# Routing temporaries in another buffer, three load slots released by their true last readers, pass tables computed one unit pair earlier: a hybrid attention and mixture-of-experts encoder block

## The chip, the cores and the metric

The kernel runs on one core of one Trainium2 chip. The metric is the device time of one execution in microseconds (us), lower being better; the figure given for a kernel is the median over its runs. The engines are TensorE (PE in the profile; its weight loads are PEld), VectorE (DVE), ScalarE (ACT), GpSimd (POOL) and SyncE (SP). "SPq" and "ACTq" in the profile are the instruction queues of SP and ACT where they issue transfers.

## The reference: what is computed

One encoder layer over 256 tokens of width 1024, all in float32: RMS norm and one input projection; grouped attention with 8 heads beside dilated-window attention with 8 heads; an output projection onto the residual stream; then a mixture of experts and a final RMS norm. The mixture is the part that matters here:

```python
logits = (h @ w_router + b_router)           # 32 experts
top_vals, top_idx = lax.top_k(logits, 4)     # 4 experts per token
gates = jax.nn.softmax(top_vals, axis=-1)
...
g = xb @ w_gate[e] + b_gate[e]               # w_gate, w_up, w_down: 1024 x 1024 per expert
u = xb @ w_up[e] + b_up[e]
act = (clip(u, -7, 7) + 1.0) * (min(g, 7) * sigmoid(1.702 * min(g, 7)))
y = (act @ w_down[e] + b_down[e]) * weight_of_token
```

The weights of the 32 experts are 32 x 12 MB, and every expert's are read.

## The kernel before

**Passes.** Routing is sorted into passes. A pass takes up to 32 token slots of one expert: TensorE gathers the tokens (L831), multiplies by gate and up weights (`gates_and_ups`, L886), turns rows (L915, L922), multiplies by the down weights (`downs`, L902) and adds the weighted result into four PSUM banks that hold the residual (`spread`, L932). An expert with more than 32 tokens takes several passes over the same weights.

**Units and places.** Weights come in loads ("units") of 1 MB, 12 per expert: u = 0 to 7 alternate gate and up (two of them are a unit pair), u = 8 to 11 are down. This text numbers the loads n = 12 e + u, from 0 to 383. Load n goes into place n mod 22. Places 0 to 14 and 16 to 20 are slots of the SBUF tensor `ring`, place 15 is the front of `wout_a`, and place 21 is `acc`. Before the experts begin, the same memory serves attention and routing: `wr` (router weights), `vv` and `part2` lie in place 18; `hT` in place 19; `qT_b`, `kT` and, before the change, the routing temporaries (`lg`, `left`, `sel`, `ew`, `ex`, `wt`, `rk`, `rkc`, `lgT`) in place 20; `acc` in place 21 holds the residual stream.

**The order of the loads** is written out by hand in SP's program, and SP waits in order: what stands behind a waiting load waits too. Loads 0 to 12 follow the places of the input projection. Loads 13 to 21 each wait for a semaphore that tells that the old content has been read (L418 on). Then SP waits for `tab_ready` and, from load 22 = PLACES on, reads from the table `tab` how many passes the previous user's expert has, and waits until `unit_used` of that unit has counted so many (L439). Behind load 25 it also loads the final gain (`fgain`, 512 KB).

**Semaphores the change touches.** `lgT_done` is raised by TensorE behind the last router matmul (L803), which is the last reader of `wr` and `hT`. `logits_done` is raised four small matmuls later (L809). `sq_done` counts ACT's sums of squares; its eighth (L508, with `kT` as scratch output) is the last use of `kT`. `r_step` counts VectorE's routing steps; `R_PSUM` is the last of them (L1226), `R_PICK` the copy of the turned routes (L1216). `residual_done` is raised by ACT behind each of two copies of `acc` into PSUM (L602).

**Pass tables.** `picks()` (L851 to L857) is a handful of small matmuls that select each pass's start and gate columns; it stands inside the first call of `gates_and_ups`. VectorE then writes `tab` (L1219, raises `tab_ready`) and `base`, `slot_p`, `gate_p` (L1221 to L1226). SP, ACT, VectorE and TensorE all read `tab` before they go on to later passes.

Of the kernel before, what the change touches and what calls it, by code (L numbers as in the profile page):

```python
# [25 lines left out]
SEQ = 256  # L26
D = 1024
TC = SEQ // P
# [8 lines left out]
E = 32  # L37
# [68 lines left out]
R_PSUM = 22  # L106
# [39 lines left out]
def encoder_kernel(nc, x, attn_norm, w_in, q_norm, k_norm, out_norm_a, out_norm_b, w_out,  # L146
                   ffn_norm, w_router, b_router, w_gate, b_gate, w_up, b_up, w_down, b_down,
                   final_norm, consts, out):
    with ExitStack() as ctx:
# [3 lines left out]
        def sem(name):  # L153
            return ctx.enter_context(nc.semaphore(name))
# [7 lines left out]
        def in_place(u, at, *dims):  # L162
# [65 lines left out]
        q_flat = qT_a[:, :, :].rearrange("p k s -> p (k s)")  # L228
        q_flat_b = qT_b.rearrange("p k s -> p (k s)")
# [1 line left out]
        rT = wo_flat[0:E, 5440:5440 + 2 * SEQ].rearrange("e (j s) -> e j s", j=2)  # L231

        lg, left, sel, ew, ex, wt, rk, rkc = (
            q_flat_b[:, i * TC * E:(i + 1) * TC * E].rearrange("p (c e) -> p c e", c=TC) for i in range(8))
        lgT = q_flat_b[:, 8 * TC * E:8 * TC * E + SEQ]


        def temp(n, size):
# [50 lines left out]
        def unit(e, u):  # L289
            return place((e * UNITS + u) % PLACES)  # L290

        def w_in_unit(u):
            return place(4 + u)
# [15 lines left out]
        sq_done = sem("sq_done")  # L309
# [28 lines left out]
        oproj_done = sem("oproj_done")  # L338
# [5 lines left out]
        lgT_done, lgT_ready = sem("lgT_done"), sem("lgT_ready")  # L344
        logits_done = sem("logits_done")
        counts_done = sem("counts_done")
        r_step = sem("r_step")
# [36 lines left out]
        def load_unit(sp, e, u):  # L384


            w, k = w_by_unit[u]
            sp.dma_start(unit(e, u).rearrange("p (k n) -> p k n", k=2),  # L388
                         w[0, e, k * P:(k + 2) * P, :].rearrange("(p k) n -> p k n", p=P)).then_inc(unit_in[u], 16)


        @block.sync
        def _(sp):
            sp.dma_start(cst[:, 0:P], consts[:, 0:P]).then_inc(ident_in, 16)
            for c in range(TC):
                sp.dma_start(acc[:, c, :], x[0, c * P:(c + 1) * P, :]).then_inc(x_in[c], 16)
            for _, col, width, u0 in PROJ:
                rows = UNIT // width
                for j in range(KC // rows):
                    sp.dma_start(  # L400
                        w_in_unit(u0 + j).rearrange("p (k n) -> p k n", n=width),
                        w_in[0, j * rows * P:(j + 1) * rows * P, col:col + width]
                        .rearrange("(k p) n -> p k n", p=P)).then_inc(proj_in[u0 + j], 16)
                if u0 == 0:
                    sp.dma_start(cst[:, P:], consts[:, P:]).then_inc(cst_in, 16)
            for i in range(4):
                sp.dma_start(wout_a[:, 2 * i:2 * i + 2, :] if i < 3 else wout_b,
                             w_out[0, 2 * i * P:2 * (i + 1) * P, :]
                             .rearrange("(k p) n -> p k n", p=P)).then_inc(wout_in[i], 16)
            for u in range(4):  # L410
                load_unit(sp, 0, u)
            for g, (_, _, width, u0) in enumerate(PROJ):
                sp.wait_ge(proj_done, 2 * g + 2)
                for j in range(KC * width // UNIT):
                    e, u = divmod(4 + u0 + j, UNITS)
                    if e:
                        sp.wait_ge(unit_in[u], 16 * e)
                    load_unit(sp, e, u)  # L418

            for n, (done, value) in enumerate(((qk_turned, 7), (qk_turned, 7), (oproj_done, 4), (pv_done, len(PAIRS)),  # L420
                                               (oproj_done, 8), (logits_done, 1), (logits_done, 1), (r_step, R_PSUM),
                                               (residual_done, TC))):
                e, u = divmod(13 + n, UNITS)
                sp.wait_ge(done, value)
                if done is residual_done:
                    sp.wait_ge(xs_done, TC)
                sp.wait_ge(unit_in[u], 16 * e)
                load_unit(sp, e, u)
            sp.wait_ge(tab_ready, 1)

            freed, upto = -1, None
            for n in range(PLACES, E * UNITS):
                e, u = divmod(n, UNITS)
                e_before, u_before = divmod(n - PLACES, UNITS)
                if e_before > freed:
                    freed = e_before
                    upto = sp.value_load(tab[0:1, freed + 1:freed + 2], min_val=1, max_val=MAX_PASSES)
                sp.wait_ge(unit_in[u], 16 * e)
                sp.wait_ge(unit_used[u_before], upto)  # L439
                load_unit(sp, e, u)  # L440
                if n == PLACES + 3:
                    sp.wait_ge(biases_done, 1)
                    sp.dma_start(fgain, final_norm.rearrange("(a d) -> a d", a=1).broadcast_to([P, D])).then_inc(fgain_in, 16)
            for c in range(TC):
                sp.wait_ge(fin_ready, c + 1)
                sp.dma_start(out[0, c * P:(c + 1) * P, :], xs[:, c, :]).then_inc(out_stored, 16)
            sp.wait_ge(out_stored, 16 * TC)
# [193 lines left out]
        def _(pe):  # L641
# [28 lines left out]
            def project(i):  # L670

                _, _, width, u0 = PROJ[i // 2]
                c, rows = i % 2, UNIT // width

                if i == 3:
                    pe.wait_ge(gains_ready, 1)
                if i == 6:
                    pe.wait_ge(v_ready, 4)
                if i == 8:
                    pe.wait_ge(rope_ready, 5)  # L680
                if i == 9:
                    pe.wait_ge(rope_ready, 6)
                    pe.wait_ge(qkT_ready, 4)
                for k in range(KC):
                    if c == 0:
                        pe.wait_ge(proj_in[u0 + k // rows], 16)
                    if i == 0:
                        pe.wait_ge(hT_ready, k // 2 + 1)
                    last = pe.matmul(banks[PROJ_BANK[i]][:, 0:width], hT[:, k, c * P:(c + 1) * P],  # L689
                                     w_in_unit(u0 + k // rows)[:, (k % rows) * width:(k % rows + 1) * width],  # L690
                                     start=(k == 0), stop=(k == KC - 1))
                last.then_inc(proj_done, 1)
# [155 lines left out]
            def picks():  # L848

                pe.wait_ge(r_step, R_PICK)  # L850
                pe.matmul(banks[3][0:1, 0:1], ones[0:1, 0:1], ones[0:1, 0:1], start=True, stop=True)  # L851
                pe.matmul(banks[3][0:1, 1:1 + E], cum[:, 0:1], ident[0:E, 0:E], start=True, stop=True)
                pe.matmul(banks[3][:, 128:128 + TABLE], ones[0:E, :], ohz[:, :], start=True, stop=True)
                for c in range(TC):
                    for j in range(2):
                        at = 192 + (2 * j + c) * TABLE
                        last = pe.matmul(banks[3][:, at:at + TABLE], rT[:, j, c * P:(c + 1) * P], oh[:, :],  # L857
                                         start=True, stop=True)
                last.then_inc(picks_done, 1)
# [12 lines left out]
            def gates_and_ups(e, first=False):  # L872

                for j in range(4):
                    if first and j == 2:
                        picks()
                    for u in (2 * j, 2 * j + 1):
                        pe.wait_ge(unit_in[u], 16 * e + 16)
                    for kk in range(2):
                        k = 2 * j + kk  # L880
                        x_k = xT[:, kk * P + j * SLOTS:kk * P + (j + 1) * SLOTS]
                        for side in range(2):
                            for half in range(2):
                                at = kk * F + half * 512
                                q = 2 * side + half
                                last = pe.matmul(banks[ROWS_BANK][q * SLOTS:(q + 1) * SLOTS, :], x_k,  # L886
                                                 unit(e, 2 * j + side)[:, at:at + 512],
                                                 start=(k == 0), stop=(k == KC - 1))
                            if kk == 1:
                                last.then_inc(unit_used[2 * j + side], 1)  # L890
# [407 lines left out]
```

## Time and profile before

| | us |
|---|---|
| median of 3 runs | 1094.63 (1093.97 to 1096.03) |
| the profiled execution | 1093.28 |
| its span in the profile | 1091.5 |
| TensorE busy | 909.8 |
| ScalarE busy | 283.4 |
| VectorE busy | 226.6 |

The profiled execution took 1093.28 us, of which the span that the profile shows is 1091.5 us; 1.8 us lie around it. Busy times overlap, and a busy TensorE is not a TensorE at its peak. The transfers of SP's queue moved 419.80 MB of the 421.21 MB in all, at a mean of 386 GB/s.

### The profile page before, as it was taken

To read this page: it belongs to the slowest core of one execution; us is meant where nothing else is said; L and a number is where in the kernel's file an instruction comes from. 1 tells how busy PE (TensorE), PEld (TensorE's weight loads), DVE (VectorE), ACT (ScalarE), POOL (GpSimd) and SP (SyncE) were. 2 spreads that over 40 slices of the span, in tenths; PEclk is the share of its full clock that TensorE was granted. 3 is DMA by queue.
4 is the path that set the end of the run, shared out by engine and by line. 5 is a ranking of instruction groups with operands and counts; after the bars stand their busy time and mean duration, and the time that the engine had idled before them with its cause. 6 is when DMAs were issued, how large, how long until landed. Compare 5 with 4: busy or idle time off the path is not lost.

```text
span 1091.5 us, 17265 instructions
## 1 busy us (share of the span) xinstructions
PE 909.8 (83%) x6801; PEld 362.0 (33%) x6801; DVE 226.6 (21%) x670; ACT 283.4 (26%) x456; POOL 14.3 (1%) x36
## 2 busy tenths in 40 slices
PE   7999999999995996666579999999788665656996
PEld 4556643333331332121123333333223121111332
DVE  3245432122220221111112211222112110101221
ACT  1223233233230331111113332332213111101332
POOL 1200000000000000000000000000000000000000
PEclk9999989999997998888889999999989878888999
DMA  9963239999999999999999999999999999999995
GB/s 321 410 272 154 87 121 371 422 421 421 421 421 421 422 421 420 421 421 422 421 421 422 421 421 421 421 420 421 422 422 420 421 421 422 421 421 421 421 421 227
DMA packets 64384, 421.21 MB, mean 386 GB/s; under 512 B 8012, under 2 KB 9192, under 8 KB 15176
## 3 DMA queue, kind: packets, MB, share of 16 engines
q1 hardware_dynamic: 62656, 419.80, 93.3%
q10 hardware_dynamic: 1672, 0.62, 0.2%
q8 instruction: 40, 0.66, 0.2%
q14 instruction: 16, 0.13, 0.0%
HBM read 419.35 MB, written 1.05 MB: 385 GB/s over the span
## 4 chain that ended last, share of the span: by engine, by line
DMA 37%; PE 33%; SPq 21%; ACT 4%; DVE 2%; issue 2%; DVEq 0%; ACTq 0%; POOL 0%
SPq L388 21%; DMA ring<-w_up 20%; DMA ring<-w_down 12%; PE bank L886 11%; PE bank L902 7%; PE bank L689 4%; DMA wout_a<-w_down 2%; DMA wout_a<-w_up 2%; ACT L624 2%; PE sums L689 2%; PE bank L831 2%; PE bank L755 1%; PE sums L755 1%; PE bank L718 1%; PE bank L741 1%
## 5 line engine op out<-in xcount | busy, mean ns | idle before, releaser
L886 PE MATMUL bank<-ring,wout_a 128*32 128x512 f32 x2792 | 397.3, 663 | 136.8 <-DMA ring<-w_up 113.3
L886 PEld LDWEIGHTS bank<-ring,wout_a 128*32 128x32 f32 x2792 | 115.1, 117 | 403.3 <-issue 402.5
L902 PE MATMUL bank<-ring,wout_a 128*32 128x512 f32 x1424 | 168.4, 600 | 21.9 <-DVE wout_a L1259 14.1
L1247 DVE TENSOR_TENSOR wout_a<-bank,qT_a 128x512 f32<-128x512 f32 x48 | 33.2, 692 | 702.7 <-PE bank L915 702.7
L621 ACT ACTIVATE wout_a<-bank 128x512 f32<-128x512 f32 x48 | 28.7, 597 | 432.0 <-PE bank L886 432.0
L932 PE MATMUL sums<-wout_a 64*128 64x512 f32 x384 | 95.4, 615 | 0.8 <-ACT wout_a L628 0.8
L902 PEld LDWEIGHTS bank<-ring,wout_a 128*32 128x32 f32 x1424 | 48.1, 110 | 108.6 <-issue 60.2
L628 ACT ACTIVATE wout_a<-bank 128x512 f32<-128x512 f32 x48 | 28.7, 597 | 194.9 <-PE bank L902 194.9
L621 ACT ACT_TABLE_LOAD x48 | 61.6, 1283 | 9.8 <-DVE tab L1219 9.0
L624 ACT ACT_TABLE_LOAD x48 | 61.6, 1283 | 0.9
L831 PE MATMUL bank<-xs,wout_a 128*32 128x256 f32 x784 | 55.4, 397 | 0.7 <-DVE wout_a L1181 0.7
L886 PE MATMUL bank<-acc,wout_a 128*32 128x512 f32 x168 | 45.7, 671 | 0.0
L831 PEld LDWEIGHTS bank<-xs,wout_a 128*32 128x32 f32 x784 | 31.6, 118 | 39.8 <-issue 33.8
L932 PEld LDWEIGHTS sums<-wout_a 64*128 64x128 f32 x384 | 33.1, 186 | 32.1 <-issue 32.1
L689 PE MATMUL bank<-ring 128*128 128x512 f32 x96 | 42.3, 595 | 0.0
L915 PE MATMUL bank<-cst,wout_a 128*128 128x128 f32 x192 | 30.3, 280 | 0.0
L886 PE MATMUL bank<-wout_a 128*32 128x512 f32 x112 | 29.9, 660 | 0.0
L1238 DVE TENSOR_SCALAR wout_a<-cst,slot_p,gate_p 128x128 f32<-128x128 f32 x96 | 28.7, 342 | 0.0
L626 ACT ACTIVATE wout_a<-bank 128x256 f32<-128x256 f32 x48 | 18.4, 383 | 37.3 <-PE bank L922 37.3
L915 PEld LDWEIGHTS bank<-cst,wout_a 128*128 128x128 f32 x192 | 20.1, 140 | 20.1 <-issue 19.7
L689 PEld LDWEIGHTS bank<-ring 128*128 128x128 f32 x96 | 17.9, 190 | 20.9 <-issue 20.9
L1256 DVE TENSOR_TENSOR wout_a<-wout_a 128x256 f32<-128x256 f32 x48 | 20.4, 425 | 20.3 <-ACT wout_a L624 20.3
(183 smaller groups left out, 561.0 us busy)
## 6 DMA issues: line engine op xcount, KB each, us to landing
ring<-w_gate SPq DMA_DIRECT2D x128, 1024.0 KB, 26.6
ring<-w_down SPq DMA_DIRECT2D x117, 1024.0 KB, 26.2
ring<-w_up SPq DMA_DIRECT2D x105, 1024.0 KB, 26.9
acc<-w_up SPq DMA_DIRECT2D x12, 1024.0 KB, 26.7
wout_a<-w_up SPq DMA_DIRECT2D x11, 1024.0 KB, 28.0
ring<-w_in SPq DMA_DIRECT2D x9, 1024.0 KB, 14.3
wout_a<-w_down SPq DMA_DIRECT2D x6, 1024.0 KB, 26.4
acc<-w_down SPq DMA_DIRECT2D x5, 1024.0 KB, 26.5
```

The source lines that it names most:

```text
L388: sp.dma_start(unit(e, u).rearrange("p (k n) -> p k n", k=2), w[0, e, k * P:(k + 2) * P, :].rearrange("(p k) n -> p k n", p=P)).then_inc(u ...
L621: act.activation(in_twos_out(gurow), in_twos(banks[ROWS_BANK][:, :]), ACT.Copy).then_inc(gurow_ready, 1)
L624: act.activation(sg, g_part, ACT.Sigmoid, scale=ALPHA).then_inc(sig_ready, 1)
L628: act.activation(yrows, banks[Y_BANK][:, :], ACT.Copy).then_inc(yrows_ready, 1)
L689: last = pe.matmul(banks[PROJ_BANK[i]][:, 0:width], hT[:, k, c * P:(c + 1) * P], w_in_unit(u0 + k // rows)[:, (k % rows) * width:(k % rows ...
L831: last = pe.matmul(banks[X_BANK][q * SLOTS:(q + 1) * SLOTS, 0:256], S[:, c, :], xs[:, c, q * 256:(q + 1) * 256], start=(c == 0), stop=(c = ...
L886: last = pe.matmul(banks[ROWS_BANK][q * SLOTS:(q + 1) * SLOTS, :], x_k, unit(e, 2 * j + side)[:, at:at + 512], start=(k == 0), stop=(k == ...
L902: last = pe.matmul(banks[Y_BANK][q * SLOTS:(q + 1) * SLOTS, :], act_t[:, act_at(k):act_at(k) + SLOTS], unit(e, u)[:, at:at + 512], start=( ...
L915: last = pe.transpose(banks[TURNED_BANK][:, m * P:(m + 1) * P], gurow[:, m * P:(m + 1) * P], ident)
L932: out_of = pe.matmul(banks[SUM_BANK[2 * c + half]], GT[rows, c * P:(c + 1) * P], yrows[rows, :], start=False, stop=last, skip_group_check= ...
L1238: last = dve.tensor_scalar(G[:, c, :], iota_four, slot_p[:, c, bass.ds(p, 1)], gate_p[:, c, bass.ds(p, 1)], ALU.is_equal, ALU.mult)
L1247: dve.tensor_tensor(gu.rearrange("p (b s) -> p b s", s=SLOTS), banks[TURNED_BANK][:, :].rearrange("p (b s) -> p b s", s=SLOTS), bias_e[:, ...
```

## The change

Three edits. The nine routing temporaries move from `qT_b` (place 20) to the back of `qT_a`, a tensor outside all places. Loads 18 and 19 wait for `lgT_done` instead of `logits_done`, and load 20 waits for the eighth `sq_done` instead of `r_step` at `R_PSUM`. In the first pass `picks()` stands behind the first unit pair of `gates_and_ups` instead of behind the second.

```diff
-            q_flat_b[:, i * TC * E:(i + 1) * TC * E].rearrange("p (c e) -> p c e", c=TC) for i in range(8))
-        lgT = q_flat_b[:, 8 * TC * E:8 * TC * E + SEQ]
+            q_flat[:, (8 + i) * TC * E:(9 + i) * TC * E].rearrange("p (c e) -> p c e", c=TC) for i in range(8))
+        lgT = q_flat[:, 16 * TC * E:16 * TC * E + SEQ]
...
             for n, (done, value) in enumerate(((qk_turned, 7), (qk_turned, 7), (oproj_done, 4), (pv_done, len(PAIRS)),
-                                               (oproj_done, 8), (logits_done, 1), (logits_done, 1), (r_step, R_PSUM),
+                                               (oproj_done, 8), (lgT_done, 1), (lgT_done, 1), (sq_done, 8),
                                                (residual_done, TC))):
...
                 for j in range(4):
-                    if first and j == 2:
+                    if first and j == 1:
                         picks()
```

## Rows read from the trace of the kernel before

**Rows 1.** The page's part 2: GB/s moved in 40 equal slices of the span.

```profile
GB/s 321 410 272 154 87 121 371 422 421 421 421 421 421 422 421 420 421 421 422 421 421 422 421 421 421 421 420 421 422 422 420 421 421 422 421 421 421 421 421 227
```

**Rows 2.** Busy time by stretch (us from the start); last: PEclk, DMA share, GB/s.

```profile
150.00:157.00 7.00, 6.01 (x51) 4.46 (x51) 2.66 (x18) 3.72 (x7) 0.00 (x0) 0.73 0.87 318
157.00:165.00 8.00, 8.00 (x62) 3.07 (x64) 2.93 (x11) 0.00 (x0) 0.00 (x0) 0.81 0.00 0
165.00:168.00 3.00, 3.00 (x38) 1.04 (x32) 0.92 (x5) 1.67 (x2) 0.00 (x0) 1.00 0.65 186
168.00:178.00 10.00, 9.70 (x52) 3.83 (x48) 3.36 (x10) 2.68 (x5) 0.00 (x0) 0.83 1.02 427
...
240.00:340.00 100.00, 92.12 (x800) 34.30 (x796) 19.62 (x60) 31.53 (x44) 0.00 (x0) 0.98 1.01 421
```

**Rows 3.** The timeline of SP's queue (start us, us, what): its load issues.

```profile
149.25 0.33 SPq L388 DMA_DIRECT2D ring<-w_gate  x1
...
165.05 0.33 SPq L388 DMA_DIRECT2D ring<-w_down  x1
165.48 0.83 SPq L388 DMA_DIRECT2D acc<-w_down  x1
167.24 0.81 SPq L388 DMA_DIRECT2D ring<-w_down  x2
...
207.38 21.18 SPq L388 DMA_DIRECT2D ring<-w_down  x3
...
227.75 0.80 SPq L388 DMA_DIRECT2D ring<-w_down  x2
```

**Rows 4.** From issue to landing, of the loads issued at 165.05, 167.24, 207.38, 227.75.

```profile
DMA to landing us min/median/max: 5.5/5.5/5.5
...
DMA to landing us min/median/max: 8.3/8.3/8.3
...
DMA to landing us min/median/max: 27.6/27.6/27.6
...
DMA to landing us min/median/max: 9.7/9.7/9.7
```

**Rows 5.** The timeline of all engines from 145 to 168 us.

```profile
145.67 0.19 ACT L508 ACTIVATION_READ_ACCUMULATOR ring<-acc 128x1 f32 x1
...
146.62 1.38 PE L803 MATMUL bank<-ring 128*32 128x256 f32 x16
...
151.68 1.00 ACT L602 ACTIVATE sums<-acc 128x1024 f32<-128x1024 f32 x1
...
157.74 4.77 PE L886 MATMUL bank<-ring,wout_a 128*32 128x512 f32 x32
...
158.62 0.68 DVE L1216 COPY wout_a<-bank 32x512 f32<-32x512 f32 x1
...
162.44 0.18 PE L851 MATMUL bank<-cst 1*1 1x1 f32 x2
...
163.88 3.64 PE L886 MATMUL bank<-ring,wout_a 128*32 128x512 f32 x32
164.06 0.18 DVE L1219 CAST tab<-bank 1x33 int32<-1x33 f32 x1 [4.76 <-PE bank L857]
...
164.73 0.29 DVE L1226 COPY gate_p<-bank 128x128 f32<-128x128 f32 x1
```

**Rows 6.** The timeline of TensorE: starts of passes; in brackets its idle time and what ended it.

```profile
193.38 5.36 PE L886 MATMUL bank<-ring,wout_a 128*32 128x512 f32 x48
...
211.01 7.05 PE L886 MATMUL bank<-ring,wout_a 128*32 128x512 f32 x64
...
225.75 7.08 PE L886 MATMUL bank<-ring,wout_a 128*32 128x512 f32 x64
```

**Rows 7.** TensorE's waits from 300 to 352 us: total us, times, longest.

```profile
PE bank L886 <- DMA ring<-w_up: 9.3, 3, 4.0
```

**Rows 8.** The transfer of the down biases, ACT's queue: KB and us to landing.

```profile
bg<-b_down ACTq DMA_DIRECT2D x1, 128.0 KB, 5.6
```

## The prediction

> **What bounds the kernel now.** I read the page's slices of the span first. They show two regimes: the transfer rate falls to 87 and 121 GB/s in the fifth and sixth slice, and from the eighth on it stands at 420 to 422 GB/s until the last [rows 1]. So from about 190 us on the sixteen transfer engines are the bound, and nothing that TensorE does later can help; the stretches bear it out, 421 GB/s with a transfer share of 1.01 over a hundred microseconds [rows 2]. At that rate one load of 1 MB (1048576 bytes) takes 1048576 / 421000 = 2.49 us. The end is then: the time at which the saturated stream starts, plus the loads still to come times 2.49 us, plus a tail that doesn't change. A change can gain in two ways only: more loads done before the stream starts, or an earlier start. It loses if the stream runs dry later.
>
> The stretches around 160 us show where the stream starts. From 157 to 165 nothing is transferred at all (0 GB/s), from 165 to 168 it is 186 GB/s, and from 168 it is full [rows 2]. SP's queue tells why. Load 18 went out at 149.25, and load 19 right behind it. Load 20 went out only at 165.05, load 21 at 165.48, then load 22 and 23 at 167.24 [rows 3]. Load 20 waited for VectorE's last routing step, which ended at 164.73 + 0.29 = 165.02 [rows 5]. Load 21, whose own condition was met at 151.68 + 1.00 = 152.68 [rows 5], stood behind it in the same queue.
>
> **The change part by part.**
>
> *Loads 18 and 19, released by the router matmul.* It ends at 146.62 + 1.38 = 148.0 [rows 5], so load 18 goes out at about 148.05 instead of 149.25 [rows 3]. By itself this is worth nothing: both loads lie ahead of an idle stretch of at least 8 us [rows 2], and they are not the first to be needed. If that idle stretch were gone, it would be worth up to 1.2 us.
>
> *Load 20, released by the eighth sum of squares.* That sum was read out at 145.67 + 0.19 = 145.86 [rows 5], before the loads ahead of it are free, so load 20 follows load 19 at about 149 instead of at 165.05. *Load 21* is no longer behind it and goes out at its own condition, about 152.7. Four loads from about 149.6 take 4 x 2.49 = 10 us and are through by about 160. So two loads, 20 and 21, move out of the saturated stream into an idle stretch: 2 x 2.49 = 4.98 us. Who else uses the engines then? The down biases, 128 KB, from ACT's queue: 5.6 us to landing with loads 18 and 19 in flight [rows 8]. They are needed behind the first pass's gate matmuls, after 163.88 + 3.64 = 167.5 [rows 5]; even if they came last behind all four loads (160) there are 7 us of cover. Cost nothing.
>
> *The temporaries in another tensor.* The same instructions on the same shapes, only at other addresses of the same memory. Nothing added, nothing moved in time. Their cost or gain is nothing.
>
> *The pass tables behind the first unit pair.* Before, the first two pairs (32 matmuls) ran from 157.74 to about 162.4, and the picks began at 162.44 [rows 5]. 32 matmuls at the full clock take 3.4 us from start to start (3.64 with the last one's own length) [rows 5], so the second pair took 1.7 us and the first pair ended at about 160.7. The picks start there: 1.75 us earlier. They must wait for the turned routes, ready at 158.62 + 0.68 = 159.30 [rows 5], 1.4 us before; so no new wait. TensorE's own total is unchanged, the picks have only changed places with a pair. The table `tab` was written at 164.06 + 0.18 = 164.24 and is now written at about 162.5. SP then needs what it needed before between the end of issue 21 and issue 22: 165.48 + 0.83 = 166.31 to 167.24, or 0.93 us [rows 3]. So load 22 goes out at about 163.5. Its place, that of unit 0, has been free since 160.7. Loads 24, 26 and 28 need the second, third and fourth pair, free at about 163.9, 165.6 and 167.3, which is faster than the 2 x 2.49 us that two loads take. The other engines that read the tables get them 1.75 us sooner and still wait for TensorE: no gain there.
>
> **Sum of the lead, in two ways.** By what moves: 4.98 us for two loads less, plus an earlier first load of the stream, 165.05 (load 20 before) against 163.5 (load 22 now), 1.55 us; together 6.5 us. By landings: load 22 landed at 167.24 + 8.3 = 175.5; now it is issued on an empty queue, as load 20 was, and should take that one's 5.5 us, landing at 169.0; the lead is 6.5 us [rows 3, 4].
>
> By the fit in the Trainium skill (DMA: Bandwidth & Descriptors, "Anatomy of one DMA", given there for another issue path) a lone megabyte would take about 2.0 + 2.4 = 4.4 us, and the lead would be 7.6 us; the trace has 5.5 us, and that is what the sum uses.
>
> **Does the lead last?** The next place where the stream could run dry is where SP waits for a place. Load 45 went out at 207.38, then SP stood still for nearly 18 us, and load 46 went out at 227.75 [rows 3], because its place is free only when the last pass of expert 2, begun at 225.75 [rows 6], is through its first pair. Load 45 landed at 207.38 + 27.6 = 235.0 and load 46 at 227.75 + 9.7 = 237.45, 2.5 us behind it [rows 3, 4]: the queue had not run dry, but a load on an empty queue would have landed at 227.75 + 5.5 = 233.3, so the reserve was only 4.2 us. A lead of 6.5 eats it up unless TensorE comes earlier too. It does: its pass that began at 193.38 took 17.63 us to the next start, while the one behind it took 14.74 (225.75 - 211.01) [rows 6]; the 2.9 us between were waits for loads, which now arrive 6.5 us sooner. So load 46 is issued at 227.75 - 2.9 = 224.85 and could land at 230.35; the stream wants it at 237.45 - 6.5 = 230.95. It is in time, by 0.6 us. I take 0.1 us of loss for engines that run out at different moments. From 300 to 352 TensorE waited 9.3 us for loads [rows 7], more than any lead that is left to catch up, so from there on both run as before, only earlier.
>
> So the gain is 6.4 us. The profiled execution would come to 1093.28 - 6.4 = 1086.9; the median of the runs stands 1.35 us above the profiled one, and I forecast 1094.63 - 6.4 = 1088.2 us.
>
> **Bounds.** The start of the picks: if the whole first pair ran at 2.4 GHz it would end at 157.74 + 1.7 = 159.45, and the lead grows by 1.25 us to 7.7, if TensorE follows; if it ran wholly at 1.2 GHz it would end at 161.1, with picks of twice their 1.45 us, and the table would come at about 164.4: a lead of 4.6. I take 160.7, since the same work precedes the rise. Load 46: from no loss to 2.3 us (TensorE gets none of its 2.9 us back; 233.25 against 230.95), a gain of 4.2. I take the first end, because the waits are removed by arithmetic. The moved temporaries and the busier memory side: no row shows an engine slowed by a transfer beside it (the pass pitch of 14.74 stands in the saturated stretch), so 0 on both sides.
>
> **Rivals.**
>
> 1. *The lead is given back in part at load 46.* For it: the reserve is only 0.6 us. TensorE must win back its 2.9 us, and whatever makes its first passes later by x costs x - 0.6. Without any recovery the gain is 4.2 us: 1090.4. Chance 0.15 for a gain of 2.2 to 5.4.
>
> 2. *TensorE's clock.* The granted clock was 0.73 and 0.81 in the two stretches around 157 and 1.00 from 165 to 168 [rows 2]; it is either 1.2 or 2.4 GHz, and the rise came in the first pair, just where the small picks now stand. If they keep it at 1.2 GHz through the other three pairs, 48 matmuls cost 3 x 1.7 = 5.1 us more and the picks 1.45. TensorE is 6.5 us late, load 46 goes out at 231.4 and lands at 236.9 instead of 237.45. The gain is 0.6 us: 1094.0. Against it: before, the picks ran at the full clock and the next pairs too. Chance 0.09, with all gains within 2.2 us either way. The Trainium skill (TensorE: Matmul & The Clock Gate, "What's actually happening") says that the clock's default is the lower one and recent activity sets it; nearly idle small matmuls set earlier would speak for this rival.
>
> 3. *The changed order is a wait (slower).* The picks wait for the turned routes with only one pair as cover. If those came later than 160.7, TensorE would stand still for the difference, and with it the pairs, the first down products and load 46. The place is the start of the picks; the margin is 1.4 us; beyond it each microsecond delays TensorE by one, and the stream only when load 46 is late. It is slower than before when load 46 lands after 237.45, that is when TensorE is 7.1 us later than forecast, so the routes would have to come 8.5 us after 159.30. Coming 12 us late, they would make TensorE 10.6 us late and give 1094.63 + 10.6 - 7.1 = 1098.1. Against it: all rows of the routing lie before, and none is touched. Chance 0.04, with the other ways to be slower.
>
> 4. *The release does nothing*: loads 20 and 21 are hidden anyway. It would need a stream that doesn't start at 165 but is filled already; the eight microseconds at 0 GB/s exclude it. It is counted in rival 2's share.
>
> **How the numbers follow.** Forecast (gain 5.4 to 7.8): 0.72, of its own range 1087.0 to 1089.2. Rival 1: 0.15. Rivals 2 and 4: 0.09. Rival 3: 0.04. The range has to leave out no more than 2 in 10: it takes the forecast and most of rival 1, from a gain of 7.8 to one of 3.2: 1086.8 to 1091.4. 0.2% of the time is 2.2 us, about what this measurement can tell from no change. Faster: 0.72 + 0.15 = 0.87. Within: 0.09. Slower: 0.04.
>
> **What would show each step.** In the profile after: loads 18, 19 and 20 issued between 148 and 150 and load 21 near 152.7; the stretch from 150 to 157 near 420 GB/s and transfers until about 160; `tab` written near 162.5, load 22 issued near 163.5 and landed near 169; loads 45 and 46 landing near 228.5 and 231; the pass that began at 193.38 as short as the others; the final span near 1085. I am wrong if TensorE's first passes begin later, if the rate drops between 225 and 231, or if the first pair and the picks run at another clock.

## The result: 6.3 to 6.6 us faster

| | before | changed |
|---|---|---|
| median, us (8 runs each) | 1093.24 (1092.70 to 1096.03) | 1086.95 (1086.53 to 1090.02) |
| profiled execution, us | 1093.28 | 1086.84 |
| its span, us | 1091.5 | 1085.0 |

The ratio is 0.994, with a 95% interval of 0.9931 to 0.995: 6.6 us, from 5.5 to 7.5. The difference of the medians is 6.29 us, that of the two spans 6.5 us. The eight runs of before include the three that the prediction started from; the other five were faster, and the median fell from 1094.63 to 1093.24. That matters below.

The changed kernel's transfer rate by slices of the span, against [rows 1]:

```profile
GB/s 321 409 279 155 88 199 385 422 419 421 421 421 421 421 421 421 421 421 420 421 422 421 420 422 421 422 420 422 422 420 421 422 420 421 422 420 422 421 420 220
```

Only the sixth and seventh slices have gained more than 10 GB/s, 121 to 199 and 371 to 385. Everything behind them is the same stream, started earlier. Finer, against [rows 2] (stretch; busy time and instructions of PE, PEld, DVE, ACT, POOL; granted clock, transfer share, GB/s):

```profile
150.00:157.00 7.00, 6.01 (x50) 4.29 (x49) 2.69 (x16) 3.61 (x7) 0.00 (x0) 0.69 1.00 380
157.00:160.00 3.00, 3.00 (x18) 0.59 (x16) 1.72 (x7) 0.00 (x0) 0.00 (x0) 0.58 1.02 423
160.00:163.00 3.00, 3.00 (x30) 1.73 (x30) 0.89 (x4) 0.01 (x1) 0.00 (x0) 1.00 0.04 16
163.00:165.00 2.00, 2.00 (x24) 0.65 (x20) 0.90 (x4) 1.28 (x1) 0.00 (x0) 1.00 0.50 106
165.00:168.00 3.00, 3.00 (x37) 1.06 (x30) 0.00 (x0) 0.61 (x2) 0.00 (x0) 1.00 1.00 410
```

From 150 to 157 the transfers ran at 380 GB/s with a share of 1.00, not at the nearly 420 that the prediction gave as a sign. Their engines are busy until 160, all but idle to 163 (16 GB/s), and full from 165. Before, nothing moved from 157 to 165. SP's queue says why, against [rows 3]:

```profile
147.64 0.33 SPq L388 DMA_DIRECT2D ring<-w_gate  x1
148.06 0.38 SPq L388 DMA_DIRECT2D ring<-w_up  x1
148.54 0.38 SPq L388 DMA_DIRECT2D ring<-w_down  x1
152.30 0.33 SPq L388 DMA_DIRECT2D acc<-w_down  x1
...
162.95 0.81 SPq L388 DMA_DIRECT2D ring<-w_down  x2
...
198.23 27.01 SPq L388 DMA_DIRECT2D ring<-w_down  x4
...
224.44 0.80 SPq L388 DMA_DIRECT2D ring<-w_down  x2
```

These are loads 18, 19, 20 and 21, then 22 with 23, and at the end load 46, issued at 224.44 instead of 227.75. The work between, against [rows 5]:

```profile
146.22 1.38 PE L803 MATMUL bank<-ring 128*32 128x256 f32 x16
...
157.33 3.00 PE L886 MATMUL bank<-ring,wout_a 128*32 128x512 f32 x16
...
158.21 0.68 DVE L1216 COPY wout_a<-bank 32x512 f32<-32x512 f32 x1
...
160.25 0.18 PE L851 MATMUL bank<-cst 1*1 1x1 f32 x2
...
161.88 0.18 DVE L1219 CAST tab<-bank 1x33 int32<-1x33 f32 x1 [2.99 <-PE bank L857]
```

The routes were copied at 158.89, the picks began at 160.25, and `tab` was written at 162.06 instead of 164.24. In this execution everything ahead of the change stands 0.4 us earlier too (the router matmul at 146.22 against 146.62), so of the spans' 6.5 us some 6.1 belong to the change. TensorE's passes, against [rows 6]:

```profile
192.92 7.08 PE L886 MATMUL bank<-ring,wout_a 128*32 128x512 f32 x64
...
207.68 7.08 PE L886 MATMUL bank<-ring,wout_a 128*32 128x512 f32 x64
...
222.45 7.08 PE L886 MATMUL bank<-ring,wout_a 128*32 128x512 f32 x64
```

The pass that began at 193.38 and took 17.6 us to the next one now takes 14.76. The waits of 2.9 us are gone. From issue to landing, loads 22 and 46, against [rows 4]:

```profile
DMA to landing us min/median/max: 5.3/5.3/5.3
...
DMA to landing us min/median/max: 6.1/7.1/8.1
```

Load 22 landed at 162.95 + 5.3 = 168.25 (175.5 before). Of the second row, which is for loads 46 and 47, the smaller value is load 46's: it landed at 224.44 + 6.1 = 230.54 (237.45 before). Before, it took 9.7 us because load 45 was still 7 us from landing; now the queue had almost run out.

### The profile page after: what moved, and what is told of

Same layout as the page of the kernel before. It is cut to its first block, busy times and chain, and to the rows that moved or that the text cites. A ratio compares the mean times of both kernels' runs of the same rounds, so it can differ in the third digit from the quotient of the medians.

```text
span 1085.0 us, 17265 instructions
## 1 busy us (share of the span) xinstructions
PE 912.4 (84%) x6801; PEld 365.9 (34%) x6801; DVE 226.7 (21%) x670; ACT 283.5 (26%) x456; POOL 14.3 (1%) x36
## 4 chain that ended last, share of the span: by engine, by line
PE 41%; DMA 30%; SPq 19%; ACT 5%; DVE 3%; issue 2%; DVEq 0%; ACTq 0%; POOL 0%
DMA ring<-w_up 25%; SPq L388 19%; PE bank L886 16%; PE bank L902 9%; PE bank L689 4%; ACT L624 3%; DMA ring<-w_down 3%; DMA wout_a<-w_up 2%; PE bank L831 2%; PE sums L689 2%; PE bank L755 1%; PE sums L755 1%; DVE wout_a L1256 1%; DVE wout_a L1259 1%; ACT wout_a L624 1%
## 5 line engine op out<-in xcount | busy, mean ns | idle before, releaser
L886 PEld LDWEIGHTS bank<-ring,wout_a 128*32 128x32 f32 x2792 | 116.6, 117 | 396.4 <-issue 394.2
L902 PEld LDWEIGHTS bank<-ring,wout_a 128*32 128x32 f32 x1424 | 48.9, 110 | 104.2 <-issue 63.9
L886 PE MATMUL bank<-acc,wout_a 128*32 128x512 f32 x168 | 42.2, 626 | 0.0
L886 PE MATMUL bank<-wout_a 128*32 128x512 f32 x112 | 33.2, 723 | 0.0
```

The lines of the kernel that those rows point to most:

```text
L902: last = pe.matmul(banks[Y_BANK][q * SLOTS:(q + 1) * SLOTS, :], act_t[:, act_at(k):act_at(k) + SLOTS], unit(e, u)[:, at:at + 512], start=( ...
```

## The experiments

Each kernel is told by its difference from the kernel before or from the changed one. Ratios are to the kernel before, run beside it on the same chip. Two readings of every profile carry the study, and this table has them for all kernels (us): when load 46 landed, and what is left of the span behind that.

| kernel | load 22 landed | load 46 issued | load 46 landed | span | rest |
|---|---|---|---|---|---|
| before | 175.5 | 227.75 | 237.45 | 1091.5 | 854.0 |
| before, again | 175.0 | 227.78 | 237.5 | 1091.9 | 854.4 |
| before, TensorE late | 177.8 | 230.61 | 239.2 | 1093.4 | 854.2 |
| picks alone | 174.9 | 226.55 | 236.25 | 1090.4 | 854.1 |
| releases alone | 170.6 | 224.39 | 233.5 | 1087.1 | 853.6 |
| changed | 168.25 | 224.44 | 230.5 | 1085.0 | 854.5 |
| changed, again | 170.8 | 226.73 | 233.0 | 1086.9 | 853.9 |
| without 18 and 19 | 168.3 | 224.39 | 230.5 | 1084.6 | 854.1 |
| picks ahead of all pairs | 171.7 | 229.99 | 237.1 | 1090.2 | 853.1 |
| changed, TensorE late | 170.6 | 230.87 | 235.7 | 1089.6 | 853.9 |
| biases later | 168.9 | 221.66 | 231.4 | 1085.3 | 853.9 |
| early table | 165.9 | 223.50 | 229.2 | 1082.9 | 853.7 |
| early table, late picks | 167.9 | 225.36 | 230.7 | 1084.8 | 854.1 |
| early table, biases later | 164.7 | 220.33 | 227.7 | 1081.9 | 854.2 |

The last column is 853.1 to 854.5 in fourteen profiles of twelve different kernels, while the span runs from 1081.9 to 1093.4. So what a kernel does to the time, it has done by the landing of load 46, to within 1.4 us; differences below that can't be read from this column.

The ratios of different experiments are not all taken against the same runs of before. The median of before was 1093.24 beside the changed kernel, 1095.57 beside experiments 1 to 4, 1094.12 beside 5 to 8, 1094.18 beside 9 to 11, and 1094.21 beside 12; these last four sets ran on four different chips. Kernels of one set are compared best.

**1. The releases alone.** The picks go back behind the second pair.

```diff
-                    if first and j == 1:
+                    if first and j == 2:
```

> The changed kernel with the picks back behind the second unit pair, so only the moved temporaries and the three releases. Theory (loads taken out of the saturated stream, plus an earlier first load of it): loads 20 and 21 move into the idle stretch (4.98 us); tab is written at about 164.2 as before, load 22 issued at about 165.2 and landed 5.4 us later at 170.6, against 175.5 before: 4.9 us faster than before, ratio about 0.9955. Rival (the releases do nothing by themselves, the gain comes from the earlier tables): within 0.5 us of before.

Measured: ratio 0.9953 (0.9936 to 0.997), 5.1 us (3.3 to 7.0); the profiled spans differ by 4.4. Load 22 landed at 170.6, to the tenth as expected. The rival is out: most of the gain is here.

**2. The picks alone.** The kernel before with the opposite edit (`j == 2` becomes `j == 1`).

> The kernel before with the picks alone moved behind the first unit pair. Theory: tab and the last routing step come 1.75 to 2.2 us earlier, load 20 goes out at about 163.0 instead of 165.05, and everything behind it follows: 1.7 to 2.1 us faster than before, ratio about 0.9983. The two parts, this and the releases, add up to the whole change. Rival (the earlier tables serve only where load 20 is already out of the way): no difference.

Measured: ratio 0.9968 (0.9956 to 0.9979), 3.5 us, more than the 1.7 to 2.1 expected. The profile shows load 20 issued at 163.47 instead of 165.05 and load 46 landed 1.2 us earlier, its span 1.1 us shorter. So the picks alone do help, against the rival, by 1.1 us in the profile and 3.5 by the ratio. Why the ratio shows more stays open; single executions of one kernel differ by as much (experiment 8). The two parts by their ratios, 5.1 + 3.5 = 8.6 us, exceed the whole's 6.6, which was measured beside other runs of before. In the set of these two, experiment 3 stands in for the whole change with 7.8 us (6.2 to 9.4). So the parts add up within the noise, and no closer than that is shown.

**3. Without the earlier release of loads 18 and 19.**

```diff
-   (oproj_done, 8), (lgT_done, 1), (lgT_done, 1), (sq_done, 8),
+   (oproj_done, 8), (logits_done, 1), (logits_done, 1), (sq_done, 8),
```

> The changed kernel with loads 18 and 19 waiting for logits_done again; load 20 keeps its new release. Theory: loads 18 to 20 go out at about 149 instead of 147.6, still far ahead of the end of the idle stretch, so the same time as the changed kernel, about 6.3 us faster than before (ratio 0.994), within 0.3 us of it. Rival (the earlier release matters): 1.2 us of the gain are lost.

Measured: ratio 0.9929 (0.9914 to 0.9943); median 1086.55 against the changed kernel's 1086.95. Loads 18 to 20 were issued at 148.71 to 150.24, 1.1 to 1.7 us later, and load 22 landed at 168.3 and load 46 at 230.5, as in the changed kernel. This release is worth nothing that can be seen, and the rival is out.

**4. The picks ahead of all pairs** (`j == 1` becomes `j == 0` in the changed kernel).

> The changed kernel with the picks ahead of the first unit pair. They then wait for the turned routes (158.9), so TensorE stands still for about 1.6 us, and the tables come 0.7 to 1.3 us earlier than in the changed kernel. Theory (the lead is capped where load 46 waits for the place that the last pass of expert 2 frees): load 22 goes out up to 1.3 us earlier, but load 46 is issued about 1.6 us later and lands near 231.3 to 232 instead of 230.5, so 0.8 to 1.5 us slower than the changed kernel, 4.8 to 5.5 us faster than before (ratio 0.9950 to 0.9956). Rival (only the start of the stream counts): 1 us faster than the changed kernel (ratio 0.993).

Measured: ratio 0.9958 (0.9944 to 0.9972), 4.6 us. That is 2 us less gain than the changed kernel's ratio, and beside experiment 3, in the same set, the median is 4.0 us higher (1090.57 against 1086.55). The sign is the theory's, the size is larger than its 0.8 to 1.5 us, and the path is partly another. The routes came at 160.6, the picks waited for them (1.64 us idle), and the granted clock stayed at its lower level until 168. The table `tab` was written at 163.7, 1.6 us later than in the changed kernel, and this execution was already 1.7 us later where VectorE first writes turned tokens (158.37 against 156.65). Load 22 went out only at 167.03: behind `tab`, SP waited up to 2.5 us for the place that the first unit pair frees, and all four pairs took 9.48 us at the lower clock. TensorE was 5.6 us late (its pass at 198.47), load 46 went out at 229.99, and the rate had fallen to 176 GB/s from 230 to 232. The prediction's second and third rivals describe such a clock and such a wait: they are mechanisms of this kernel, one edit away. How much each of the two costs here was not separated.

**5 and 6. TensorE made late, before and after the change.** The same lines in both kernels:

```diff
+                if first:
+                    keep_busy(14, ROWS_BANK)
                 turn_gates(p)
```

> The kernel before, with 14 extra 128 x 128 matmuls (identity, into a scratch bank) in TensorE's first pass, behind the down biases: TensorE's passes begin about 4 us later (up to 8 if they run at 1.2 GHz). Theory (load 46 has a reserve, and TensorE's 2.9 us of waits for loads between 193 and 211 are another): of 4 us, 2.9 are taken up by the waits and the rest by the reserve of 4.2 us, so the time is that of before, within 1 us (ratio 0.9995 to 1.001). Rival (TensorE's first passes are on the path that sets the end): 4 us slower, ratio 1.0037.

> The changed kernel with the same 14 extra matmuls in TensorE's first pass. Theory: here the waits are gone and the reserve at load 46 is under 1 us, so about 3.4 of the 4 us are lost (more if the extra matmuls run at 1.2 GHz): load 46 is issued near 228.4 instead of 224.44, lands near 233.8 to 234.5, and the kernel is only 2.5 to 3.5 us faster than before (ratio 0.9968 to 0.9977). Rival (a lead, once won, is kept): still 6.3 us faster, ratio 0.994.

The extra work is this row, and it is the same in both kernels but for its start:

```profile
174.19 3.39 PE L655 MATMUL bank<-cst 128*128 128x128 f32 x28
```

The pass that began at 193.38 before and at 192.92 after the change now began at 199.09 and 199.34. Less what each execution was already late at VectorE's first write of turned tokens (1.5 and 2.0 us), TensorE was 4.2 and 4.4 us later there.

Measured: before, ratio 1.0006 (0.9997 to 1.0015), a loss of 0.7 us that may be anything from nothing to 1.6; after, 0.9977 (0.9968 to 0.9986), so that 2.5 us of gain are left. The changed kernel run again in the same set (experiment 8) gained 6.8. So about 4 us of lateness cost at most 1.6 us in one kernel and 4.3 us in the other. Both rivals are out. The profiles show a smaller loss: against experiment 8, whose execution was as late at the turned tokens (158.75 and 158.65), load 46 went out 4.1 us later and landed 2.6 us later, and the span is 2.7 us longer. The stretches of the late changed kernel show the place (columns as in [rows 2]):

```profile
226.00:228.00 2.00, 2.00 (x24) 0.66 (x19) 0.58 (x3) 0.00 (x0) 0.00 (x0) 1.00 0.99 414
228.00:230.00 2.00, 2.00 (x24) 0.79 (x20) 0.00 (x0) 0.84 (x2) 0.00 (x0) 1.00 0.19 78
230.00:232.00 2.00, 2.00 (x24) 0.75 (x20) 0.00 (x0) 1.04 (x1) 0.00 (x0) 1.00 0.15 16
232.00:234.00 2.00, 2.00 (x24) 0.67 (x19) 0.00 (x0) 0.00 (x0) 0.00 (x0) 1.00 0.77 315
```

The stream ran dry at 228 and waited for load 46, which SP issued here:

```profile
230.87 0.81 SPq L388 DMA_DIRECT2D ring<-w_down  x2
```

The kernel before, made late by the same work, stayed full in the same two stretches:

```profile
228.00:230.00 2.00, 2.00 (x24) 0.72 (x20) 0.00 (x0) 1.10 (x2) 0.00 (x0) 1.00 1.05 438
230.00:232.00 2.00, 2.00 (x24) 0.69 (x20) 0.00 (x0) 0.78 (x1) 0.00 (x0) 1.00 0.99 410
```

**7. The table made on its own, earlier.** Two of the picks' matmuls move ahead of the first pair.

```diff
+            pe.wait_ge(r_step, R_WT + 1)
+            pe.matmul(banks[2][0:1, 128:129], ones[0:1, 0:1], ones[0:1, 0:1], start=True, stop=True)
+            pe.matmul(banks[2][0:1, 129:129 + E], cum[:, 0:1], ident[0:E, 0:E], start=True, stop=True)\
+              .then_inc(ends_turned, 1)
...
+            dve.wait_ge(ends_turned, 1)
+            dve.tensor_copy(tab[:, :], banks[2][0:1, 128:129 + E]).then_inc(tab_ready, 1)
             dve.wait_ge(turned_done, 1)
```

> The changed kernel, with the two matmuls that make tab taken out of the picks and set ahead of the first unit pair (their input is ready there), in another PSUM bank, and VectorE's write of tab ahead of its copy of the turned routes. tab is written near 158.5, so load 22 waits only for the first unit pair and goes out near 160.3 instead of 162.95, with hardly any idle stretch of the transfer engines left. Theory (cap at load 46): TensorE is no earlier, so load 46 is issued at 224.4 as in the changed kernel and lands no earlier than 229.8; the gain over the changed kernel is 0 to 0.8 us (ratio to before 0.9932 to 0.994). Rival (only the start of the stream counts): 2.6 us faster than the changed kernel, ratio 0.9916.

Measured: median 1084.88, ratio 0.9921 (0.9908 to 0.9935), 8.6 us faster than before and about 2 us faster than the changed kernel (1087.28 in the same set). My 0 to 0.8 us is a miss, and the rival's 2.6 us is nearer. The runs' times alone would favour the rival; the profile doesn't, for the stream did run dry:

```profile
224.00:226.00 2.00, 2.00 (x24) 0.79 (x20) 0.00 (x0) 0.00 (x0) 0.00 (x0) 1.00 0.82 254
```

Load 22 landed 2.35 us earlier than in the changed kernel's first profile and load 46 only 1.3 us earlier. But load 46 was issued at 223.50, not at 224.4. I had taken TensorE's time from the changed kernel's profile, where the first pass's down products ran slowly:

```profile
173.03 5.34 PE L902 MATMUL bank<-ring,wout_a 128*32 128x512 f32 x32 [0.30 <-issue]
```

With the early table the same 32 matmuls ran at the full clock (same columns; they stand at another line number there):

```profile
173.62 3.64 PE L901 MATMUL bank<-ring,wout_a 128*32 128x512 f32 x32 [0.30 <-issue]
```

These 1.7 us are enough for the earlier issue. That the early table brought the full clock is not shown, because the kernel before has both values, in its first profile and in that of experiment 12:

```profile
173.49 5.34 PE L902 MATMUL bank<-ring,wout_a 128*32 128x512 f32 x32 [0.30 <-issue]
```

```profile
173.45 3.64 PE L902 MATMUL bank<-ring,wout_a 128*32 128x512 f32 x32 [0.30 <-issue]
```

The cap is real, as experiments 5 and 6 show; what I missed is how far it moves with the clock from one execution to the next. How much of the 2 us belongs to the edit stays open.

**8. The changed kernel once more.**

> The changed kernel again, on the chip of these runs, as their common reference: 6.3 us faster than before, ratio 0.994.

Measured: median 1087.28, ratio 0.9938 (0.9926 to 0.9951). Its profiled execution took 1088.70 us, 1.9 more than the first one of the same kernel. VectorE's first write of turned tokens shows where they part, here:

```profile
158.75 0.42 DVE L1203 TENSOR_TENSOR wout_a<-bank,gains 128x256 f32<-128x256 f32 x1 [1.93 <-PE bank L869]
```

and in the first profile of the changed kernel:

```profile
156.65 0.42 DVE L1203 TENSOR_TENSOR wout_a<-bank,gains 128x256 f32<-128x256 f32 x1 [1.92 <-PE bank L869]
```

The 2.1 us arose ahead of this write; behind it the spans agree within 0.2 us (1086.9 - 158.75 = 928.15, and 1085.0 - 156.65 = 928.35). The stretches of the two say what happened, the slower execution first:

```profile
150.00:153.00 3.00, 3.00 (x21) 2.96 (x21) 1.18 (x10) 2.31 (x4) 0.00 (x0) 0.80 0.96 399
...
159.00:162.00 3.00, 3.00 (x18) 0.61 (x17) 1.81 (x7) 0.00 (x0) 0.00 (x0) 0.50 0.57 235
```

```profile
150.00:153.00 3.00, 2.75 (x26) 2.58 (x25) 0.81 (x6) 3.00 (x6) 0.00 (x0) 0.95 1.00 410
...
159.00:162.00 3.00, 3.00 (x30) 1.67 (x26) 0.12 (x2) 0.00 (x0) 0.00 (x0) 0.91 0.38 158
```

TensorE's clock fell earlier (0.80 against 0.95) and rose later (0.50 against 0.91): routing ran for longer at 1.2 GHz. That is 1.3 of the 2.1 us, for the router matmul had already begun 0.8 us later (147.01 against 146.22). The 0.8 us come from a second fall of the clock ahead of routing, in the output projection, here in the slower execution and then in the first profile:

```profile
129.17 3.02 PE L755 MATMUL sums<-wout_a,ring 128*128 128x512 f32 x4
```

```profile
129.42 1.98 PE L755 MATMUL sums<-wout_a,ring 128*128 128x512 f32 x4 [0.35 <-DVE ring L990]
```

The slower execution was 0.3 us ahead there. It ran at 0.50 from 128 to 130 and 0.67 to 132, the other at 1.00.

**9. The down biases out of the first pass.**

```diff
-                if first:
-                    down_biases()
-                else:
+                if not first:
                     spread(p)
...
+                if e == 7:
+                    down_biases()
```

> The changed kernel with the eight matmuls of the down biases (3.7 us) taken out of TensorE's first pass and set ahead of the passes of expert 7, where TensorE waits for loads. TensorE's first pass ends about 1.5 us earlier, so load 46 is issued at about 222.9 instead of 224.44, and the stream's own pace then sets its landing. Theory (in the changed kernel the reserve at load 46 is nearly used up, but the start of the stream still sets the time): 0 to 0.6 us faster than the changed kernel, and much less spread over the runs than its 2 to 3 us, if TensorE's lateness makes that spread (ratio to before 0.9935 to 0.994). Rival (the cap at load 46 already costs the changed kernel its whole TensorE time): 1.5 us faster.

Measured: ratio 0.9942 (0.9925 to 0.9959), the same as the changed kernel. Load 46 was issued at 221.66 and landed 9.7 us later, at 231.4: with nearly 3 us more of reserve it landed 0.9 us later than in the changed kernel's first profile, whose load 22 had also landed 0.7 us earlier. So in the changed kernel the start of the stream sets the time, and the rival is out. TensorE won more than the 1.5 us expected, because the down products behind the removed biases ran in 3.64 us here and not in 5.34. The spread was not smaller (1086.40 to 1091.12), which speaks against TensorE's lateness at load 46 as its source.

**10. Early table and biases later.** The diffs of 7 and 9 together.

> The early table (as in the run with the early table) together with the down biases ahead of expert 7. With the early table alone load 46 was issued at 223.5 and the rate fell to 254 GB/s from 224 to 226: the stream had run dry. Theory (cap at load 46): TensorE now comes about 1.5 us earlier, load 46 is issued at about 222.0 and lands near 228, so this is 0.8 to 1.3 us faster than the early table alone, about 9.5 us faster than before (ratio 0.991 to 0.9918), with a span of load 46's landing plus 854 us. Rival (the early table's gain was whole already): the same time as with the early table alone, ratio 0.9921.

Measured: median 1085.23 (1083.66 to 1087.05), ratio 0.9919 (0.9903 to 0.9934). In the profile the dry patch is gone:

```profile
224.00:226.00 2.00, 2.00 (x32) 0.87 (x24) 0.00 (x0) 0.50 (x1) 0.00 (x0) 1.00 1.01 422
```

and the span is the shortest of all, 1081.9, though 0.9 us of that arose ahead of VectorE's first write of turned tokens (the write of turned tokens stood at 156.21 against 157.14 with the early table alone). The medians and ratios don't tell it from the early table alone, so the 0.8 to 1.3 us expected are not shown, and the rival stands. The early table is the version that beats both kernels; for the biases' place neither a gain nor a cost was measured.

**11. Early table, picks back behind the second pair.** The diffs of 7 and 1 together.

> The early table with the picks back behind the second unit pair. Theory: SP needs only tab, so with tab made on its own the place of the picks is without effect: the same time as with the early table alone (ratio about 0.992, within 0.5 us). Rival (the other pass tables, read by VectorE, matter too): 1.7 us slower than that.

Measured: ratio 0.9927 (0.9913 to 0.994), median 1086.65. The median is 1.8 us above experiment 7's, as the rival has it; the ratio differs by 0.0006, and its interval holds both expectations. The profile favours the theory: its write of turned tokens stood 1.8 us later (158.94 against 157.14), and behind it the spans agree (925.86 and 925.76). But this is one profile of each, and experiment 12 shows that the write is an uncertain mark, by 1.2 us. It stays open.

**12. The kernel before against itself.**

> The kernel before against itself, for the level and the spread. Theory (what differs between executions of one kernel lies ahead of TensorE's first pass, in how long the clock stays at 1.2 GHz during routing; behind it nothing differs): ratio 1.000, and the span counted from VectorE's first write of turned tokens (L1203; 157.06 in the profile before) is 934.4 us within 0.3 us, wherever that write stands, between 156.2 and 159. Rival (the spread is made later, in the saturated stream): that write stands at 157 again and the rest differs by the 1 to 3 us that single executions differ.

Measured: ratio 1.0008 (0.9998 to 1.0018). The write of turned tokens stood at 156.28, and the rest was 935.6, not 934.4 within 0.3. Neither theory nor rival: the clock was still 0.70 from 159 to 162 (0.82 in the first profile), so part of the lost time lay in the first unit pairs, behind my mark. Counted from the landing of load 46 the two agree within 0.4 us (854.0, 854.4). So for both kernels that were profiled twice the difference was made ahead of that landing. The clock is not all of it: the router matmul of this execution began 1.5 us earlier than in the first profile (145.12 against 146.62), with a granted clock of 1.00 in both up to there. What made that difference stays open.

## Why the prediction was right or wrong

**The bound, and the two regimes: right.** The gain lies in two slices, and the stream behind them is unchanged.

**Loads 20 and 21 into the idle stretch: right.** They were issued at 148.54 and 152.30 and the transfers ended at 160. Experiment 1 bears the term out: 5.1 us (3.3 to 7.0), and 4.4 in the spans, where 4.98 were reckoned. **Loads 18 and 19: right**, worth nothing (experiment 3).

**Picks earlier by 1.75 us: right.** They began 2.2 us earlier and `tab` came 2.2 us earlier, of which 0.4 is this execution's own earlier start; 1.8 are left. No new wait arose: the routes had been ready for 1.36 us.

**The lead of 6.5 us: right, a little small.** Load 22 landed 7.3 us earlier, 6.9 without the common 0.4; forecast at 163.5 + 5.5, measured at 162.95 + 5.3. The Trainium skill's fit (DMA: Bandwidth & Descriptors, "Anatomy of one DMA"), made for another issue path, gives an estimate of 4.4 us for a lone megabyte; load 22 on an empty queue took 4.7 to 5.6 us here, so the trace's row was the better guide.

**The reserve at load 46: right.** The waits of 2.9 us vanished, load 46 was issued at 224.44 (forecast 224.85) and landed at 230.54 (230.95). A small loss showed, 397 GB/s from 226 to 228 where 421 is the rule. Experiments 5 and 6 are the test of this step: about 4 us of lateness cost 0.7 us before (1.6 at most), and 4.3 us after.

**The level: wrong, and with it the range.** This is the step that failed: the term of 1.35 us by which, in the prediction's words, "the median of the runs stands 1.35 us above the profiled one". The gain of 6.4 us was taken off 1094.63 for that reason. In the eight runs the term measured nothing: their median is 1093.24, and the profiled execution took 1093.28. So 1088.2 was 1.25 us too high. The range's low end of 1086.8 was meant as a gain of 7.8 us, but taken off 1093.24 it is one of only 6.4. The changed kernel's median of 1086.95 lies just above it; the gain of the paired ratio, 6.6 us, puts the time at about 1086.7, just below. (The same working also gives 1087.0 as the time for a gain of 7.8, where 1094.63 - 7.8 is 1086.8.)

Three runs with a spread of 2.1 us cannot fix a level to 1 us, and the range had no term for it. Eight runs don't fix it either: the later sets, with 11 to 23 runs of before on four chips, have medians of 1094.12 to 1095.57, beside which 1094.63 is no outlier. What spreads the runs was traced in part to a resource that the prediction looked at and only used for a rival, TensorE's clock: two falls of it moved one kernel's profile by about 2 us (experiment 8).

Taken from the profiled execution, 1086.9 would have been met by 1086.84. That closeness is partly luck: both executions had come to about the same point ahead of the first pass (157.06 and 156.65), and the next profile of the changed kernel took 1088.70.

**The rivals.** The lead was not given back at load 46, the clock was 1.00 from 160 to 168, behind the start of the picks, and the picks waited for nothing. But experiment 4 has the second and third of them together.

## What to carry to other kernels

Where a stream saturates the transfer engines to the end, count the loads that are done before it starts and the microsecond at which it starts, and then look for the next place where its queue waits for a slot: the reserve there decides how much of a lead is kept, and it is read as the landing of the load that waits minus its issue minus the time on an empty queue. A hand-written queue in order is worth a look for a satisfied load behind an unsatisfied one; here one late release held back two. And a forecast of time needs a level and a spread of its own, apart from the gain.

## What the runs showed of the hardware that was not expected

TensorE's granted clock was 0.50 to 0.60 from 153 to 156 in all fourteen profiles, while the engine was counted busy for 2.26 to 2.70 of those 3 us with the small matmuls of routing, and it rose again only in the first unit pair or behind it. The moment of both differs from execution to execution: at 159 to 162 it was 0.50, 0.70, 0.82 and 0.91 in two profiles each of the kernel before and the changed one, whose TensorE work is the same up to the end of the first unit pair. The Trainium skill (TensorE: Matmul & The Clock Gate, "What's actually happening") has the lower clock as the default and activity as what lifts it; these profiles show the lower level between stretches of heavy work, with few gaps.

Two more such places show in some executions and not in others. From 128 to 130 us the clock was 0.50 to 0.54 in five profiles (experiments 4, 5, 6, 8 and 11) and 1.00 in the other nine, with TensorE busy for 1.35 of the 2 us before. In these five VectorE's first write of turned tokens stood at 158.4 to 158.9, in the nine others at 156.2 to 157.2. And 32 down products at about 173 us took 5.34 or 3.64 us, both in the same kernel. Every kernel here has a spread of 2 to 5 us over its runs; that the clock makes the most of it is likely, but only the profiled executions can show it, and in the kernel before 1.5 us arose at a clock of 1.00 (experiment 12).

A load of 1 MB on an empty queue landed 4.7 to 5.6 us after its issue (load 22, ten profiles), one at the end of a full queue after 27.6 us, at the same 421 GB/s.
